# One inference step on eight cores: the role comparisons gathered at the top, and the 92-row core's program laid first

### What is the reference?

```
def in_proj(x, norm_g, w_in, q_g, k_g):
    h = rms_norm(x, norm_g) @ w_in              # 2048 -> q, k, v, u, g_attn, g_pool
    ...
def merge_and_ffn(x, o_attn, o_pool, g_attn, g_pool, w_attn_proj, w_out, norm2_g, w_gate_up, w_down):
    a = o_attn.reshape(b, t, ATTN_WIDTH) @ w_attn_proj
    mixed = jax.nn.sigmoid(g_attn) * a + jax.nn.sigmoid(g_pool) * o_pool
    h = x + mixed @ w_out
    gate, up = jnp.split(rms_norm(h, norm2_g) @ w_gate_up, 2, axis=-1)
    return h + (jax.nn.silu(gate) * up) @ w_down
```

### Which lines change?

The list of programs now begins with many, so that the roles are 0 many, 1 few4, 2 few3 and 3 few2. The chooser is nested the other way: it first compares role < 3, then role < 2, then role < 1; a comparison that holds goes on to the next one, and many stands right under the last. The Else parts, with few4, few3 and few2, follow in this order, so that each of these three is reached by one jump from the comparison that fails. The programs themselves are unchanged.

```diff
-ROLES = [*FEW_ROLES.values(), Role("many", MANY, P, False, 4.5, 1, 5, 4, 3, 3)]
+ROLES = [Role("many", MANY, P, False, 4.5, 1, 5, 4, 3, 3), *FEW_ROLES.values()]
...
-role_of = lambda core: FEW_ROLES[ceil(end_of(PART_OF[core]) / P)] if PART_OF[core] else ROLES[-1]
+role_of = lambda core: FEW_ROLES[ceil(end_of(PART_OF[core]) / P)] if PART_OF[core] else ROLES[0]
...
             def choose(i):
-                if i == len(made) - 1:
+                if i == 0:
+                    made[0][k](engine)
+                    return
+                with engine.If(role < i):
+                    choose(i - 1)
+                with engine.Else():
                     made[i][k](engine)
-                    return
-                with engine.If(role == i):
-                    made[i][k](engine)
-                with engine.Else():
-                    choose(i + 1)
-
-            choose(0)
+
+            choose(len(made) - 1)
```

### What did one profiled run look like?

One profiled execution on the slowest core, in us unless ns is written; L12 is line 12 of the kernel. 1 busy time (PEld: TensorE's weight loads), 2 busy tenths in 40 slices (PEclk: granted clock), 3 DMA queues, 4 the chain that ended last, 5 costly groups with the idle time before them and its releaser, 6 DMA issues.

```text
span 863.1 us, 8355 instructions; the slowest of 8 cores (818.4 to 863.1 us)
## 1 busy us (share of the span) xinstructions
PE 687.1 (80%) x3327; PEld 282.7 (33%) x3327; DVE 220.0 (25%) x326; ACT 197.9 (23%) x328; POOL 78.5 (9%) x82
## 2 busy tenths in 40 slices
PE   4999899998989899996987676667676767676663
PEld 3555555545655566632321111111111111111110
DVE  5811541127656555225210000000000000000000
ACT  6411431135655635251121000101000100000000
POOL 5910000001322322100000000000000000000000
PEclk9999999999999999997999999999999999999998
DMA  8999989924876879899999999999999999999995
GB/s 326 347 295 288 298 268 284 283 68 143 286 229 233 267 264 397 294 281 337 321 332 325 331 329 328 327 327 329 322 337 316 342 318 340 315 341 318 339 322 175
DMA packets 71071, 257.29 MB, mean 298 GB/s; under 512 B 8249, under 2 KB 8377, under 8 KB 70896
## 3 DMA queue, kind: packets, MB, share of 16 engines
q1 hardware_dynamic: 66000, 239.19, 84.7%
q0 software_dynamic: 5024, 17.49, 6.2%
HBM read 255.52 MB, written 1.17 MB: 297 GB/s over the span
## 4 chain that ended last, share of the span: by engine, by line
DMA 50%; PE 36%; DVE 4%; ACT 3%; POOL 3%; issue 2%; SPq 0%; DVEq 0%; ACTq 0%; POOLq 0%
DMA few_raw<-weights 47%; PE ps L672 19%; PE ps L733 11%; DMA few_x_own<-x_own 2%; POOL few_total L1599 2%; PE ps L701 2%; PE ps L877 1%; ACT few_w_hi L950 1%; PE ps L804 1%; PE ps L818 1%; POOL few_xq L1595 1%; PE ps L834 1%; DVE few_w_lo L1252 1%; PE ps L772 0%; DMA few_x_raw<-xT 0%
## 5 line engine op out<-in xcount | busy, mean ns | idle before, releaser
L733 PE MATMUL ps<-few_raw,few_h_x 128*64 128x512 f32 x704 | 189.2, 620 | 82.3 <-DMA few_raw<-weights 81.6
L733 PE MATMUL ps<-few_raw,few_act_x 128*64 128x512 f32 x352 | 96.0, 627 | 43.9 <-DMA few_raw<-weights 43.6
L672 PE MATMUL ps<-few_w_hi,few_xb_hi 128*128 128x512 f32 x274 | 118.1, 431 | 14.8 <-DVE few_w_lo L1252 14.8
L733 PEld LDWEIGHTS ps<-few_raw,few_h_x 128*64 128x64 f32 x704 | 35.6, 135 | 226.5 <-DMA few_raw<-weights 222.2
L672 PE MATMUL ps<-few_w_hi,few_xb_lo 128*128 128x512 f32 x274 | 109.4, 399 | 0.0
L672 PE MATMUL ps<-few_w_lo,few_xb_hi 128*128 128x512 f32 x274 | 109.0, 398 | 0.0
L733 PE MATMUL ps<-few_raw,few_xq 128*64 128x512 f32 x320 | 74.7, 604 | 1.0 <-POOL few_xq L1595 1.0
L1252 DVE TENSOR_TENSOR few_w_lo<-few_raw,few_w_hi 128x1024 fp32r<-128x1024 f32 x41 | 53.0, 1293 | 75.2 <-ACT few_w_hi L950 75.2
L672 PEld LDWEIGHTS ps<-few_w_hi,few_xb_hi 128*128 128x128 f32 x274 | 51.7, 189 | 47.8 <-issue 20.8
L733 PEld LDWEIGHTS ps<-few_raw,few_act_x 128*64 128x64 f32 x352 | 17.9, 136 | 121.1 <-DMA few_raw<-weights 120.3
L950 ACT CAST few_w_hi<-few_raw 128x1024 fp32r<-128x1024 f32 x41 | 42.7, 1041 | 61.1 <-DMA few_raw<-weights 30.4
(11 more groups left out here) (175 smaller groups left out, 515.9 us busy)
## 6 DMA issues: line engine op xcount, KB each, us to landing
few_raw<-weights SPq DMA_DIRECT2D x444, 512.0 KB, 18.7
few_x_raw<-xT SPq DMA_DIRECT2D x8, 516.0 KB, 10.5
few_psc<-pool_scale SPq DMA_DIRECT2D x1, 512.0 KB, 6.9
few_x_own<-x_own SPq DMA_DIRECT2D x1, 512.0 KB, 20.1
y<-few_y SPq DMA_DIRECT2D x4, 128.0 KB, 15.6
few_const<-const SPq DMA_DIRECT2D x1, 462.5 KB, 9.5
few_kc<-cache_k,few_index_k POOLq DMA_INDIRECT x16, 7.0
few_vc<-cache_v,few_index_v POOLq DMA_INDIRECT x16, 8.4
```

The lines of the kernel that those rows point to most:

```text
L672: mm = nc.tensor.matmul(out, x, w[:, k, :], start=start and i == 0, stop=stop and i == 2)
L733: mm = nc.tensor.matmul(bank(i)[k * s.ROWS:(k + 1) * s.ROWS, :], operand(i)[:, at, 0:s.ROWS], raw(n)[:, k, :], start=j == 0, stop=kt >= BL ...
```

### How fast was the old version?

| core | program | span, us | first load issued (parameters), us |
|---|---|---|---|
| 0 | many | 862.9 | 16.52 |
| 1 | few4 | 863.1 | 2.18 |
| 2 | few2 | 822.4 | 12.89 |
| 3 | few4 | 859.9 | 2.17 |
| 4 | few2 | 818.4 | 11.08 |
| 5 | few4 | 857.7 | 2.17 |
| 6 | few3 | 831.3 | 5.24 |
| 7 | few3 | 840.4 | 6.15 |

### Did it help?

Slower: a run takes 0.88% more time than it did.

The kernel after takes 868.24 us, the median of 8 runs (864.73 to 871.25), against 859.84 us (again the median of 8 runs) for the kernel before: a ratio of 1.0088, with a 95% interval of 1.006 to 1.0116. It is slower by just under 1%: 7.6 us by the ratio, 8.4 us by the two medians. The profiled execution took 867.07 us.

What follows compares the result with a forecast made beforehand. The prediction took the late part as bound by weight loads, with bandwidth shared in pairs. Core 1 at +2.4 us and core 3 at +4.2 from a lower base put the slowest core 1 to 3 us later: 862.0 us, from 858.0 to 866.5.

Steps and rivals of the forecast that it cites:

- The sum: Core 1's end: 16 + 7 = 23 us of shared-rate loading left, 18.4 alone, less 16, so +2.4 us.
- The second term: Core 1's gain from core 0 ending 16 us earlier, its remaining loads then running at 411 instead of 329 GB/s.
- first term: Core 1's later start, taken as 7 us, shrunk to 0.8 of itself at the lone loading rate.
- Which cores set the end: The 92-row core 0 (862.9 us) and 512-token cores 1, 3 and 5 (863.1, 859.9, 857.7) set the end.
- Core 0 starts about 16 us earlier: Core 0, rid of three failed comparisons with their jumps, starts about 16 us before its earlier 28.93 us.
- Core 0 ends as much earlier as it starts: At the end of core 0, the whole 16 us of earlier start arrives as a 16 us earlier end.
- The 512-token cores start 4 to 8.5 us later, about 7: Cores 1, 3 and 5, behind one jump over the 92-row program, start about 7 us later with shared loading.
- A delay under the lone rate counts 0.8: Late loading left to a core whose neighbour has ended shrinks to 0.8 of itself, at 411 instead of 329 GB/s.
- Cores share bandwidth in pairs: In weight loading, core 1 moves 411 GB/s while core 0 has hardly begun, 328 while core 0 still loads.
- Core 0's head start comes back to core 1 at the end: Once core 0 ends 16 us earlier, core 1 loads on alone: 23 us of shared-rate loading take 18.4.
- Core 3, +4.2 us by the sum: Core 3's end: 0.8 x 7 = 5.6 us, less 0.2 x 7 for its neighbour, +4.2 from a base 3.2 lower.
- The strongest way to the other side: 512-token cores lose only 4 us and the pair ends earlier together: slowest core gains some 5 us, 855 us.

### Why the kernel became slower, and where the prediction failed

The main cause: the change puts one taken jump ahead of the 512-token program, and the core that sets the time, core 1, runs that program. Its first matmul moved from 11.97 to 21.49 us. With that jump alone, core 0 still starting late, the kernel was slower by a ratio of 1.0041 (869.88 us against 865.54 on that occasion); with two jumps by 1.0117; with the 512-token program moved back to the first place, under the gathered comparisons, the loss was gone (1.0001). The whole change measured 1.0088, and the order of the programs alone, with the old comparisons, 1.008. So about half of the loss comes from the jump by itself; the other half was measured only where core 0 started early as well, beside which the jump delays core 1 by 8.9 to 9.5 us instead of 6.2. With core 0's early start and no jump there was no loss.

The prediction was 862.0 us, from 858.0 to 866.5, with "within 0.5%" as the likeliest (0.58) and "slower by over 0.5%", which came, at 0.30. The time was 868.24: the direction of its sum was right, the size was too small, and the range too low.

The sum was +2.4 us for core 1. It can be read as two terms: 0.8 x 7 = 5.6 us for its later start, and -0.2 x 16 = -3.2 us for core 0's earlier end, after which core 1 loads at the lone rate. **The second term is the step that failed:** no net gain from core 0's head start was measured. The first was mis-sized at its input, with 7 us where 9.5 were measured. With both measured starts (9.5 and 19.0 us) the whole sum gives +3.8 us, a ratio of 1.0044, still below the measured interval of 1.006 to 1.0116. Its first term alone gives 7.6 us, near the measured loss (7.6 by the ratio, 8.4 by the medians); for the order alone it gives 7.1, where core 1 lost 8.9. Step by step:

- **Which cores set the end: right.** It named core 0 and the 512-token cores; after the change core 1 was the slowest in all 8 runs.
- **Core 0 starts about 16 us earlier: right in kind, small in size.** It was 19.0 us (first matmul at 9.90 instead of 28.93).
- **Core 0 ends as much earlier as it starts: not borne out.** It ended 29.6 us earlier between the two profiled executions, 16.4 us earlier (842.7 against 859.1) when the order alone was changed and it started 19.2 us earlier, and only 3.7 us earlier when it had a head start of 11.4 us and core 1 no jump.
- **The 512-token cores start 4 to 8.5 us later, about 7: too small for the core that counts.** Cores 5 and 3 lost 5.9 and 7.9 us, core 1 lost 9.5. The delay goes with what the neighbour does. Behind one jump, core 1 started at 18.20 us while core 0 was still silent, and at 20.84 and 21.49 while core 0 was already loading. Behind the jump, the issue of the first load on SyncE took 4.07 us instead of 0.38, with ten instruction packets on core 1's queues in the first 12 us where there had been none. The Trainium skill, in "Runtime: NRT & Kernel Launch", section "Instruction fetch mechanics", says that a taken branch out of the prefetched window has to wait for a transfer of the target's instructions; the packets on the instruction queues agree.
- **The comparisons cost next to nothing: right, as it gave them no term.** Two more of them moved core 0's first load from 2.24 to 2.40 us, no more than cores on the same path differ by. The Trainium skill, in "Advanced Engine Details and Errata", section "Control Flow Timing", gives about 108 ns for a compare-and-branch; the 0.08 us for each is near it.
- **A delay under the lone rate counts 0.8: right.** With the jump alone, 6.2 us at core 1's start were 4.9 us at its end; 0.8 x 6.2 is 5.0.
- **Cores share bandwidth in pairs: right.** At 824 to 835 us core 1 moved 328 GB/s before and 414 after, when core 0 was ending; core 3 moved 410 there before, beside a core 2 that had ended. The Trainium skill, in "HBM Reference", section "Specifications (TRN2)", says that the two cores of a pair share a stack, with about 358 GB/s for each and about 425 for one alone; the trace shows the same pattern at 328 and 414.
- **Core 0's head start comes back to core 1 at the end: this step failed.** The giving back is real (the last group of matmuls took 129.0 us instead of 139.5), but the sum had core 1 reach that point with its starting delay unchanged. It didn't: core 0's earlier loading had taken from core 1 before. This shows alone where core 0 had a head start of 11.4 us and core 1 no jump. Core 1 moved 319 GB/s instead of 413 at 12 to 24 us and came to the merged rows 4.2 us late, although it had started only 0.3 us late; at its last matmul 1.4 us were left. It ended at 863.6 us, against 863.1, where the sum would have had it gain 0.2 x 11.4 = 2.3 us (the time by itself, 1.0001 with 0.9974 to 1.0028, just reaches down to such a gain). With the jump alone, in contrast, its delay went from 6.2 us at the start to 6.4 at the merged rows; with the whole change it went from 9.5 to 15.3. The lone rate at the end pays back what the early loading took. The sum left out this other half of the account.
- **Core 3, +4.2 us by the sum: missed, without weight for the time.** Between the two profiled executions it ended 6.3 us earlier (853.6 against 859.9), though it started 7.9 us later. Its neighbour core 2 started 9.9 us earlier and ended 29.7 us earlier (792.7 against 822.4), far more than the 7 us that the sum had. Why a core that gets ahead gets further ahead was not isolated.
- **The two effects seem to do more than add.** Core 1 ended 4.9 us later with the jump alone, 0.5 with the head start alone, and 8.9 with both, the order alone being changed. The medians are of 5 to 19 runs that spread by 3 to 8 us, so the surplus of 3.5 us is rough. The later start beside a loading neighbour is some 2.6 us (20.84 against 18.20). In the middle stages the trace shows one mechanism: between the first use of the merged rows and that of h, the delay of core 1 grows by another 5.6 us with the whole change and by 3.5 with the jump alone, but not with the head start alone. There a load of the core's own rows of x arrives later, TensorE waits 3.7 us for h (2.9 with the jump alone) instead of 1.0, and the 32 matmuls behind the wait take 9.7 us (8.5) instead of 7.1, part of them at 1.2 instead of 2.4 GHz. The weight loads go on meanwhile, and most of this is made good in the next stage, so it probably adds little to the end of core 1. Why the delay grows before the merged rows with the jump and the head start together (9.5 to 15.3 us) stays open.

The strongest way to the other side that was named, a common end of the pair some 5 us earlier, did not come: core 0 ended early, and core 1 did not.

### What carries over to other kernels?

Where cores of one launch run different programs, the order of the programs in memory is a choice of who starts first: give the place that needs no jump to the core that ends last. For the program measured here, one jump meant 6 to 9.5 us of late start. A delay at the start of the slowest core was here worth 0.8 to 1.2 of itself at the end, over 860 us of work (4.9 us for 6.2, 8.9 for 8.9, and some 14 for 12.0 behind two jumps, from four runs). Before counting on a neighbour that ends early, count what its earlier loading takes in the stages before.

### What did the runs show of the hardware that had not been expected?

- A jump costs in two parts on SyncE of core 1: 4 us until the first instruction of the program, and then another 3 to 4 us in the issue of that first load (3.13 us with core 0 silent, 4.07 with core 0 loading, 0.38 with no jump). On the other cores behind one jump that issue took 2.1 to 4.6 us.
- Its cost goes with the other core of the pair. Behind one jump the first matmul of the 512-token program came at 17.54 to 18.78 us in the six cases in which the core issued its first load before its neighbour did, and at 19.82, 20.84 and 21.49 us in the three in which the neighbour had issued first.
- A head start of 11.4 us for one core of a pair moved the end of the other by only 0.5 us, though the rates in single stretches changed by a quarter (413 to 319 GB/s at 12 to 24 us).
- A core that started 9.9 us earlier, behind one jump instead of two, ended 29.7 us earlier (core 2, 822.4 to 792.7 us, in single profiled executions).
